# The second block's attention: values with V stationary, row sums divided out of the gate, keys projected first

## The edit

- The values' product is transposed: V is the stationary operand and the probabilities of all 256 tokens are the moving one, so the result comes as head width x tokens.
- It is copied undivided; silu of the gate is multiplied by the reciprocals of the row sums instead, transposed, and multiplied with the values after that, straight into `agT`.
- The keys' chunk is projected first and the queries' chunks follow, so `aqT` is filled from head 16 on. The first two heads' queries and the first key head are split within the last projection chunk. Keys and values are signalled apart, and the values are waited for after the third unit.
- In the gate's stage the row maxima, and from the second chunk on the work on the gate, stand ahead of VectorE's weight split of the unit; the silu moves by one unit, and the first four stagings for the output projection are spread over units 1, 3, 5 and 6.
- An exponential on a scrap element stands behind the square of the fifth projection chunk.

```diff
-        prec = put("prec", [P, 4, 2], F32)
+        prec = put("prec", [P, 2, 4, 2], F32)
...
-        obuf = place("obuf", [P, T, CW], F32, h0 + 84 * K)
+        obuf = place("obuf", [P, 2, 4, TOK], F32, h0 + 95 * K)
...
-            repeat(sp, 3, lambda i: [chunk(UNITS["aqkv"] + 8 * c, i, 16, a_w_in, 8, i * 1024 + c * CW) for c in range(2)])
+            for c, col in enumerate((2048, 0, 512, 1024, 1536, 2560)):
+                chunk(UNITS["aqkv"] + 8 * c, 0, 8, a_w_in, 8, col)
...
+            for c in range(6):
+                at_least(pe, sem("a_evA"), c - 1)
+                at_least(pe, sem("a_evD"), c - 1)
+                for u in range(4 if c == 0 else 0, 8):
+                    if c == 0 and u in (4, 6):
+                        pe.wait_ge(sem("tile_lo"), TILES["a"] + u // 2 + 5)
                     unit(UNITS["aqkv"] + 8 * c + u, 0, 8, c % 2, 2 * u)
-                    if u == 7:
+                    if u == 7 and c:
                         a_turn(c - 1)
...
             def ag_values(n, kv):
                 pe.wait_ge(sem("ag_pl"), n + 1)
                 at_least(pe, sem("ag_o"), n)
-                for t in range(T):
-                    tok = slice(t * P, (t + 1) * P)
-                    for kt in range(T):
-                        last = three(aux[:, 3, t * P:(t + 1) * P], aph[:, kt, tok], apl[:, kt, tok],
-                                     kvh[:, kv, 1, kt * P:(kt + 1) * P], kvl[:, kv, 1, kt * P:(kt + 1) * P], kt == 0, False)
+                for kt in range(T):
+                    keys = slice(kt * P, (kt + 1) * P)
+                    last = three(aux[:, 3, 0:TOK], kvh[:, kv, 1, keys], kvl[:, kv, 1, keys], aph[:, kt], apl[:, kt],
+                                 kt == 0, False)
                 last.then_inc(sem("ag_v"), 1)
...
                     for t in range(T):
                         last = pe.transpose(dst[:, b // 2, (b % 2) * TOK + t * P:(b % 2) * TOK + (t + 1) * P],
-                                            s1[:, t, b * P:(b + 1) * P], ident[:])
+                                            s0[:, t, b * P:(b + 1) * P], ident[:])
                 last.then_inc(sem("ag_ctr"), 1)
...
                         if u == 0 and not first:
                             ag_values(g * 4 - 1, 1 - c)
                         if u == 0:
-                            pe.wait_ge(sem("ag_kv"), g + 1)
+                            pe.wait_ge(sem("ag_kv"), g * 2 + 1)
+                        if u == 2:
+                            pe.wait_ge(sem("ag_kv"), g * 2 + 2)
                         if u % 2 == 0:
                             ag_logits(g * 4 + u // 2, u // 2, c)
                             if u:
                                 ag_values(g * 4 + u // 2 - 1, c)
                         else:
                             ag_ptr(g * 4 + u // 2, u // 2)
-                        if u == 3 and not first:
+                        if u == 5 and not first:
                             ag_turn(g - 1, acc[:, 1 - c])
...
             def a_cp(c):
                 act.wait_ge(sem("a_ctr"), c + 1)
+                at_head = (c * 4 + 16) % 20
+                A(flat(aqT[:, at_head:at_head + 2]), aux[:, 0], ACT.Copy).then_inc(sem("a_cpA"), 1)
+
+            def ag_q(n, e):
+
+                at_least(act, sem("ag_s"), n - 1)
+                A(aqh[:, e % 2], at(aqT, n), ACT.Copy).then_inc(sem("ag_qh"), 1)
+
+            def ag_keys(g, c):
+
+                at_least(act, sem("ag_v"), g * 4 - 4)
+                A(kvh[:, c, 0], at(aqT, g + 16), ACT.Copy).then_inc(sem("ag_kvh"), 1)
+
+            def ag_vals(g, c):
+                A(kvh[:, c, 1].rearrange("p (t d) -> p t d", t=T), av[:, :, ds(g * HD, HD)],
+                  ACT.Copy).then_inc(sem("ag_kvh"), 1)
+
+            for c in range(6):
                 for u in range(8):
                     split(UNITS["aqkv"] + 8 * c + u, 0, 8)
+                    if c == 5 and u == 5:
+                        act.wait_ge(sem("a_cpA"), 4)
+                        act.wait_ge(sem("a_cpD"), 4)
+                        ag_q(0, 0)
+                        ag_q(1, 1)
+                        ag_keys(0, 0)
+                if c:
+                    a_cp(c - 1)
+                if c < 5:
+                    a_ev(c, c % 2, UNITS["aqkv"] + 8 * c + 8)
                     a_sq(c)
+                    if c == 4:
+                        A(warm[:, 1:2], warm[:, 0:1], ACT.Exp)
                 else:
                     act.wait_ge(used, UNITS["aqkv"] + 48)
                     A(av[:, 0], acc[:, 1, 0], ACT.Copy).then_inc(sem("a_evA"), 1)
 
...
 
-            def ag_cp(j, src):
-                act.wait_ge(sem("ag_ctr"), j + 1)
-                A(flat(agT[:, ds(j * 4, 2)]), src, ACT.Copy).then_inc(sem("ag_cpA"), 1)
-
             def ag_silu(g, pair):
                 act.wait_ge(used, g * 8 + UNITS["ag"] + 8)
-                at_least(act, sem("ag_gated"), g)
+                at_least(act, sem("ag_ctr"), g)
                 A(s0[:], acc[:, pair], ACT.Silu).then_inc(sem("ag_silu"), 1)
 
             def ag(i):
@@ -1559,40 +1554,35 @@
                     g = i * 2 + c
                     first = isinstance(g, int) and g == 0
                     if first:
-                        act.wait_ge(sem("a_cpA"), 4)
-                        act.wait_ge(sem("a_cpD"), 4)
-                    ag_q(g * 4, 0)
-                    ag_q(g * 4 + 1, 1)
-                    if first:
                         act.wait_ge(sem("a_cpA"), 5)
                         act.wait_ge(sem("a_cpD"), 5)
                         act.wait_ge(sem("a_evA"), 6)
                         act.wait_ge(sem("a_evD"), 6)
-                    at_least(act, sem("ag_v"), g * 4 - 4)
-                    A(kvh[:, c, 0], at(aqT, g + 16), ACT.Copy)
-                    A(kvh[:, c, 1].rearrange("p (t d) -> p t d", t=T), av[:, :, ds(g * HD, HD)],
-                      ACT.Copy).then_inc(sem("ag_kvh"), 1)
+                    else:
+                        ag_q(g * 4, 0)
+                        ag_q(g * 4 + 1, 1)
+                        ag_keys(g, c)
+                    ag_vals(g, c)
                     for u in range(8):
-                        split(UNITS["ag"] + 8 * c + u, i, 16)
-                        if c == 1 and u == 6 and isinstance(i, int) and i == 1:
-                            for kt in range(4):
-                                stage("aout", agT, osh3, kt)
+                        if u != 2:
+                            split(UNITS["ag"] + 8 * c + u, i, 16)
                         if u % 2 == 0:
                             ag_exp(g * 4 + u // 2, u // 2)
                         else:
                             ag_ph(g * 4 + u // 2)
                             if u < 5:
                                 ag_q(g * 4 + u // 2 + 2, u // 2 + 2)
-                        if u == 0 and not first:
+                        if u == 1 and not first:
                             ag_silu(g - 1, 1 - c)
-                        if u == 4 and not first:
-                            ag_cp(g - 1, acc[:, 1 - c, 0])
+                        if u == 2:
+                            split(UNITS["ag"] + 8 * c + u, i, 16)
+                        if c == 1 and u in (1, 3, 5, 6) and isinstance(i, int) and i == 1:
+                            act.wait_ge(sem("ag_cpD"), 1)
+                            stage("aout", agT, osh3, (1, 3, 5, 6).index(u))
             repeat(act, 2, ag, last=True)
...
             def ag_q(n, e):
                 dve.wait_ge(sem("ag_qh"), n + 1)
                 V.tensor_tensor(aql[:, e % 2], at(aqT, n), f32(aqh[:, e % 2]), ALU.subtract).then_inc(sem("ag_q"), 1)
+
+            def ag_keys(g, c):
+                dve.wait_ge(sem("ag_kvh"), g * 2 + 1)
+                V.tensor_tensor(kvl[:, c, 0], at(aqT, g + 16), f32(kvh[:, c, 0]), ALU.subtract).then_inc(sem("ag_kv"), 1)
+
+            def ag_vals(g, c):
+                dve.wait_ge(sem("ag_kvh"), g * 2 + 2)
+                V.tensor_tensor(kvl[:, c, 1].rearrange("p (t d) -> p t d", t=T), av[:, :, ds(g * HD, HD)],
+                                f32(kvh[:, c, 1]).rearrange("p (t d) -> p t d", t=T),
+                                ALU.subtract).then_inc(sem("ag_kv"), 1)
+
+            for c in range(6):
+                w = 1 if c == 1 else 0
+                for u in range(8):
+                    split(UNITS["aqkv"] + 8 * c + u, 0, 8)
+                    if u == 5 and c == 0:
+                        gained_tables()
+                    if u == 0 and c:
+                        a_norm(c - 1, w)
+                    if u in (1, 3) and c:
+                        a_rotate(c - 1, w, u // 2)
+                    if u == 6 and c == 5:
+                        ag_q(0, 0)
+                        ag_q(1, 1)
+                        ag_keys(0, 0)
+                if c:
+                    a_cp(c - 1)
+                if c < 5:
+                    a_ev(c, c % 2, UNITS["aqkv"] + 8 * c + 8)
+                else:
```

(115 more changed lines are left out.)

## The program it belongs to

```python
def attention_mixer(h, w_in, q_gain, k_gain, w_out, cos, sin):
    proj = h @ w_in                       # 2048 x 5120
    q, k, v, g = jnp.split(proj, [A_WIDTH, A_WIDTH + A_KV_WIDTH, A_WIDTH + 2 * A_KV_WIDTH], axis=-1)
    ...
    q = apply_rope(rms_norm_2(q, q_gain), cos, sin) * (A_HEAD_DIM ** -0.5)
    k = apply_rope(rms_norm_2(k, k_gain), cos, sin)
    ...
    def block(qb):
        s = jnp.einsum('bkgqd,bskd->bkgqs', qb, k).astype(jnp.float32)
        p = jax.nn.softmax(s, axis=-1).astype(v.dtype)
        return jnp.einsum('bkgqs,bskd->bkgqd', p, v)
    ...
    return (o * jax.nn.silu(g)) @ w_out
```

## Where the time went without the edit

| | before |
|---|---|
| time, median of 3 | 2538.56 us |
| the profiled execution | 2539.93 us, span 2538.1 us |
| TensorE (PE) busy | 2490.9 us, 98% |
| VectorE (DVE) busy | 1534.1 us, 60% |
| ScalarE (ACT) busy | 1218.0 us, 48% |
| projections, 1425 to 1545 us | PE busy 118.59 of 120, DVE 102.67, ACT 56.47 |
| gate and heads, 1545 to 1684 us | PE busy 135.53 of 139, DVE 83.46, ACT 80.01 |
| granted clock, 1545 to 1578 us | 0.95 (1.00 in the stretches beside it) |

### Its profile

One profiled execution on the slowest core, in us unless ns is written; L12 is line 12 of the kernel. 1 busy time (PEld: TensorE's weight loads), 2 busy tenths in 40 slices (PEclk: granted clock), 3 DMA queues, 4 the chain that ended last, 5 costly groups with the idle time before them and its releaser, 6 DMA issues.

```text
span 2538.1 us, 33449 instructions
## 1 busy us (share of the span) xinstructions
PE 2490.9 (98%) x11598; PEld 2080.6 (82%) x11598; DVE 1534.1 (60%) x2142; ACT 1218.0 (48%) x1539; POOL 15.4 (1%) x30
## 2 busy tenths in 40 slices
PE   8999999999999999999999999999999999999997
PEld 6888878787888888887888888888888888888886
DVE  5557566565844444445556786657766566666557
ACT  5455776544644444444445445553544444444442
POOL 0000000000000000000000000000000000000000
PEclk9999999999999999999999999999999999999999
DMA  8666556776566666665666454455556555565663
GB/s 269 175 189 188 174 178 175 243 246 199 178 194 185 190 190 187 190 189 181 192 194 227 147 185 147 126 174 190 188 152 199 174 175 182 174 181 167 217 193 136
DMA packets 215299, 472.20 MB, mean 186 GB/s; under 512 B 14688, under 2 KB 26016, under 8 KB 213920
## 3 DMA queue, kind: packets, MB, share of 16 engines
q1 hardware_dynamic: 205248, 445.70, 57.3%
q10 hardware_dynamic: 7904, 14.68, 1.7%
q0 software_dynamic: 2048, 10.53, 1.2%
HBM read 464.57 MB, written 6.29 MB: 186 GB/s over the span
## 4 chain that ended last, share of the span: by engine, by line
PE 90%; DVE 4%; ACT 2%; DMA 1%; issue 1%; SPq 0%; ACTq 0%; DVEq 0%; POOLq 0%
PE acc L452 25%; PE acc L454 25%; PE acc L453 25%; PE aux L452 4%; PE aux L453 4%; PE aux L454 4%; PE aux L473 1%; ACT whi L1086 1%; DVE wlo L1701 1%; DMA raw<-r_w_out 0%; DVE h L2344 0%; DMA xT_raw<-xT 0%; DMA raw<-w_down 0%; DVE stats L2338 0%; DVE h L2347 0%
## 5 line engine op out<-in xcount | busy, mean ns | idle before, releaser
L1701 DVE TENSOR_TENSOR wlo<-raw,whi 128x1024 fp32r<-128x1024 f32 x824 | 1002.4, 1224 | 891.2 <-ACT whi L1086 886.9
L1086 ACT ACTIVATE whi<-raw 128x1024 fp32r<-128x1024 f32 x824 | 869.9, 1060 | 1126.8 <-PE acc L454 828.8
L452 PE MATMUL acc<-whi,xh 128*128 128x512 f32 (+1 forms) x2288 | 897.5, 392 | 11.3 <-DVE xl L1770 11.3
L454 PE MATMUL acc<-whi,xl 128*128 128x512 f32 (+1 forms) x2288 | 890.5, 389 | 0.0
L453 PE MATMUL acc<-wlo,xh 128*128 128x512 f32 (+1 forms) x2288 | 890.2, 389 | 0.0
L452 PEld LDWEIGHTS acc<-whi,xh 128*128 128x128 f32 x2288 | 430.9, 188 | 95.7 <-DVE xl L1770 11.7
L454 PEld LDWEIGHTS acc<-whi,xl 128*128 128x128 f32 x2288 | 430.3, 188 | 88.4
L453 PEld LDWEIGHTS acc<-wlo,xh 128*128 128x128 f32 x2288 | 431.0, 188 | 84.1
L452 PE MATMUL acc<-whi,osh 128*128 128x512 f32 x400 | 156.6, 392 | 3.0 <-DVE osl L1711 1.2
L452 PE MATMUL aux<-whi,osh 128*128 128x512 f32 x400 | 156.0, 390 | 3.5 <-DVE mixT L2036 0.9
L454 PE MATMUL acc<-whi,osl 128*128 128x512 f32 x400 | 155.8, 389 | 0.0
(11 more groups left out here) (392 smaller groups left out, 1977.4 us busy)
## 6 DMA issues: line engine op xcount, KB each, us to landing
raw<-r_w_in SPq DMA_DIRECT2D x188, 512.0 KB, 3.7
raw<-w_gate_up SPq DMA_DIRECT2D x172, 512.0 KB, 3.6
raw<-w_in SPq DMA_DIRECT2D x112, 512.0 KB, 3.8
raw<-w_down SPq DMA_DIRECT2D x84, 512.0 KB, 4.6
raw<-a_w_in SPq DMA_DIRECT2D x76, 512.0 KB, 3.7
raw<-r_w_out SPq DMA_DIRECT2D x60, 512.0 KB, 4.7
raw<-w_out SPq DMA_DIRECT2D x28, 512.0 KB, 4.8
raw<-a_w_out SPq DMA_DIRECT2D x28, 512.0 KB, 4.6
```

Of the source, the lines that this page charges most:

```text
L452: pe.matmul(dst, lh, rh, start=start, stop=False, skip_group_check=True)
L454: return pe.matmul(dst, ll, rh, start=False, stop=stop, skip_group_check=True)
L1086: A(whi[:, slot], raw[:, slot], ACT.Copy).then_inc(hi_done, 1)
L1701: V.tensor_tensor(wlo[:, slot], raw[:, slot], f32(whi[:, slot]), ALU.subtract).then_inc(lo_done, 1)
```

## Forecast, written ahead of the run

The prediction took TensorE to bound the kernel where the change acts, busy 135.53 of 139 us. Its terms, 11.2 + 1.4 + 1.3 + 0.6 = 14.5 us, gave 2524 us, with a range of 2520 to 2529.5 us.

## Measured

The kernel needs nearly the same time, 0.43% less.

The kernel takes 2527.65 us after the change (median of six runs, 2525.13 to 2528.87), against 2538.61 us for the six runs of the kernel before that were timed beside it: 11.0 us or 0.43% less, ratio 0.9957 with a 95% interval of 0.9948 to 0.9967. The profiled execution took 2528.67 us with a span of 2526.9 us.

What follows compares the result with a forecast made beforehand.

Steps and rivals of the forecast that it cites:

- TensorE bounds the stage, and matmuls that go away shorten the end: Gate and heads: TensorE busy 135.53 of 139 us, so fewer matmuls shorten the end unless a wait takes their place.
- 96 matmuls fewer are worth 11.2 us: Values' product: 96 matmuls of 256 columns replace 192 of 128, at 0.115 to 0.12 us each, about 11.2 us.
- Of the 1.9 us wait at the first logits 1.4 us goes: First logits: keys split a chunk earlier remove most of TensorE's 1.9 us wait; 0.5 us stays for the last queries' copy.
- The fall of the clock behind that wait goes with it, 1.3 us in the mean: Behind the first logits' wait: the lower clock cost 1.8 us and most likely goes too, 1.3 us in the mean.
- Half of the 2.0 us for the low part of the probabilities goes: Heads: maxima ahead of the splits take about half of three waits for the probabilities' low part, 2.0 us together.
- The scrap exponential is worth nothing, as the load that it hides lay beside TensorE's work: Scrap exponential: it hides one table load that lay beside TensorE's work anyway; no term in the sum.
- The gate's work is about as long as before: Gate's work on VectorE: about as long as before; no term in the sum.
- the 14.5 us of the sum: Whole kernel: the forecast gain, 11.2 + 1.4 + 1.3 + 0.6 = 14.5 us, giving 2524 us.

## Review

### Why the prediction was right, and which steps of it missed

The main cause of the measured outcome: TensorE sets the time, and the values' product needs 96 matmuls less, 8.6 of the 13.1 us by which the stretch from the first block's last projection to the transposes behind the attention's layer norm is shorter (363.17 and 350.03 us). Making it of 192 matmuls of 128 columns again, with V still stationary and all else as changed, cost 9.6 us (2535.73 against 2526.12 us); in the trace the stretch is 10.6 us longer, 8.3 us of it on those matmuls and 1.6 us in a fall of the clock behind the last gate's transposes. Both traces with narrow matmuls have this fall and none of the five with wide ones; whether it belongs to them stays open. With the first operands split late as well, the time was that of the kernel before (2539.26 us, ratio 1.000, 0.9991 to 1.001).

- **TensorE bounds the stage, and matmuls that go away shorten the end.** Right. VectorE and ScalarE had over 50 of 139 us to spare, and the waits that came new are small beside the gain.
- **96 matmuls fewer are worth 11.2 us.** This is the step that failed, in size. It gave the narrow matmuls 0.115 to 0.12 us by the distance of two neighbours and counted all 96 at that price. A head's twelve narrow ones took 1.29 us, with 0.06 us from the first to the second and 0.11 us between the others, and its six wide ones take 0.72 us, 0.12 us each. So such a head saves 0.57 us, 9.1 us for sixteen. The traces have 21.38 us before and 12.74 us after, 8.6 us less: some heads take 0.1 us longer in either kernel, and with wide matmuls those at the three borders between chunks 0.35 us. One distance read off the timeline is off by some per cent, and these errors grow when two large products are subtracted. The Trainium skill, in TensorE: Matmul & The Clock Gate, section "Wait — 56ns, not 53.3ns?", gives 55.6 ns at 128 columns and 215.7 ns at 512 for back-to-back matmuls at the higher clock. The traces agree roughly at 512 (0.23 us). At 128 only the first step behind a wider matmul is near it (0.06 us), and the others are twice as long (0.11 us), nearly what 256 columns take.
- **Of the 1.9 us wait at the first logits 1.4 us goes.** In direction right, 1.05 us measured; 0.8 us was left instead of 0.5. VectorE, busy for 86% of the projections in the kernel before, carried the copy of the last queries late: it ran from 1546.36 to 1547.04 us, and the first logits began at 1547.14.
- **The fall of the clock behind that wait goes with it, 1.3 us in the mean.** Right: no fall in the five traces that waited 0.8 us or less there, and a fall in the three that waited 1.9 to 2.2 us. With only the first operands split late again the kernel took 2529.83 us, and its stretch was 3.1 us longer: 1.42 us in the wait and 1.57 us behind the first logits.
- **Half of the 2.0 us for the low part of the probabilities goes.** Too little: all of it went (the logits with the waits behind them are 2.27 us shorter, and a 0.6 us wait for the exponentials went too). With the maxima behind the splits again the kernel took 2532.01 us and TensorE waited 4.0 us for exponentials, but not for the low part, so the early maxima are needed here and still are not what took the old waits away. In the timeline of the kernel before, VectorE's low part `apl`, the one that the first of them was for, stands behind a weight split and the gate's product, which had waited for the silu:

```profile
1584.52 1.23 DVE L2277 TENSOR_TENSOR s<-s,obuf 128x1024 f32<-128x1024 f32 x1 [1.36 <-ACT s L1555]
1585.66 1.22 DVE L1701 TENSOR_TENSOR wlo<-raw,whi 128x1024 fp32r<-128x1024 f32 x1
1586.80 0.68 DVE L2259 TENSOR_TENSOR apl<-aux,aph 128x512 fp32r<-128x512 f32 x1
```

The change moves the gate's product to later units; that this removed the waits is argued from these lines and was not tested by itself.
- **The scrap exponential is worth nothing, as the load that it hides lay beside TensorE's work.** The net is right and its reason is not: both places of the load cost TensorE time, and the two cancel. The 1.28 us load and the scrap exponential delayed a weight split, and the projections took 0.66 us more; without it TensorE waited 0.7 us for the first exponential. The kernel takes the same time either way (2526.38 and 2526.12 us). The Trainium skill, in ScalarE: Activation LUTs, section "What ACT_TABLE_LOAD costs", gives about 1283 ns for the load; the trace agrees with 1.28 us.
- **The gate's work is about as long as before.** Not at the end of the stage. There the last chunk's four heads are multiplied behind the transposes in two operations on one engine, 1.3 us together, where two engines had copied side by side for 0.7 us: TensorE waited 1.8 us instead of 0.9. VectorE's part in the chain, before and after:

```profile
1686.54 0.70 DVE agT L2271
```
```profile
1674.95 1.30 DVE agT L2271 x2
```

The silu, too, is waited for 0.8 us instead of 0.3.

The measured time lies in the range of 2520 to 2529.5 us, 3.7 us above the 2524 us that was forecast. The stretch is 13.1 us shorter, 1.4 us less than the 14.5 us of the sum: the matmuls were priced 2.6 us too high, the gain on the waits inside the heads was put too low, and the 0.66 us on the projections and the 0.9 us at the last gate stood in no term. That these misses nearly cancel is luck. The single prices do not add either: undone one at a time, the wide matmuls, the early split and the early maxima cost the stretch 10.6, 3.1 and 5.8 us, more than the 13.1 us together, since the last of these kernels has waits that the kernel before did not have. The measured 11.0 us are less than 13.1 in part because the first trace lost 2.1 us before the stretch began, by the landing of the input and a fall of the clock in its first 30 us. Timed once more, with a trace that had no such fall, the same kernel was 12.4 us faster than before (2526.12 against 2538.51 us). That this start explains the difference of the two medians was seen in two traces and not tested.

### What to carry to other kernels

Where TensorE is the limit, count matmuls and measure what one costs at each width over a whole run of them up to the next kind's start, since at nearly the same cost for 128 and 256 columns (0.11 and 0.12 us here) the free dimension should be filled. A short wait of TensorE may cost twice: here a wait of about 2 us ahead of the first logits brought another 1.6 us of low clock behind it, and the one of 0.8 us brought none. And a table load fetched early is not free when the engine's other work is awaited: here it cost 1.5 us up to the first logits (0.66 and 0.85 us) and saved 1.3 us behind them. Last, undoing one part of a change shows what the new arrangement needs, and not what that part was worth in the old one.

### What the runs showed of the hardware that was not expected

In this format (fp32r) twelve matmuls of 128 moving columns took 1.29 us, and six of 256 take 0.72 us, so twelve would take 1.44 us: half the columns save a tenth of the time. The timeline of the kernel with narrow matmuls, with the weight loads (PEld) that each of them has, hints at the reason:

```profile
1553.52 0.19 PEld L454 LDWEIGHTS aux<-apl,kvh 128*128 128x128 f32 x1
1553.58 0.27 PE L454 MATMUL aux<-apl,kvh 128*128 128x128 f32 x1
1553.63 0.19 PEld L455 LDWEIGHTS aux<-aph,kvl 128*128 128x128 f32 x1
1553.69 0.28 PE L455 MATMUL aux<-aph,kvl 128*128 128x128 f32 x1
```

The loads start 0.11 us apart, and each matmul starts 0.06 us behind the start of its own load; with 256 columns it starts 0.12 us behind it. So the loads may set the distance of the narrow ones. No run here has narrow matmuls that share a load, and the reason is not shown.

The clock does not fall behind each wait of about 2 us. Behind the first logits it fell in all three traces with a wait of 1.9 to 2.2 us. Behind the last gate's transposes, after the same wait of 1.8 us, it fell in two of the seven traces that have that wait (both with narrow values), as the chain of the narrow kernel shows:

```profile
1684.80 0.35 PE aux L453
1685.16 0.43 PE aux L454
...
1688.44 0.23 PE aux L453
```

And behind a wait of 2.4 us at 507 us in the first block the kernel before kept its clock (1.00 in 495 to 525 us), where the changed one fell (0.94) behind a wait of 2.5 us in both of its traces, and without the scrap exponential behind one of 2.4 us too. The window rows of the two, 495 to 525 us (the first is before; the columns are the stretch, its length, busy time of PE, PEld, DVE, ACT and POOL, granted clock, DMA share and GB/s):

```profile
495.00:525.00 30.00, 27.58 (x126) 22.62 (x125) 16.15 (x17) 10.61 (x11) 0.00 (x0) 1.00 0.90 330
```
```profile
495.00:525.00 30.00, 27.49 (x119) 22.35 (x118) 14.56 (x14) 9.83 (x10) 0.00 (x0) 0.94 0.92 328
```

So the length of the wait alone does not decide it, and what does besides stays open.
